# First mixer of a two-layer encoder: residual kept by feature, out-projection from high and low parts

**Profiler page.** How to read it: one execution, slowest core, us unless ns; L and a number is a source line. 1 busy time by engine, 2 the same in 40 slices (tenths; PEclk the granted TensorE clock), 3 DMA queues, 4 the chain that set the end, 5 groups by cost and what they waited for, 6 DMA issues and landing times.

```text
span 721.6 us, 11143 instructions
## 1 busy us (share of the span) xinstructions
PE 627.9 (87%) x4744; PEld 393.6 (55%) x4744; DVE 253.5 (35%) x586; ACT 175.8 (24%) x359; POOL 47.5 (7%) x31
## 2 busy tenths in 40 slices
PE   2999999996899999699689999999789996777874
PEld 2798998355567465266234345668547473235331
DVE  4256335124123322221324488932323221211214
ACT  4664440023101001001003346832311010001003
POOL 1222220000000000000000550000000000000000
PEclk9999999997999999999999999999899998899799
DMA  9982334994799999999999434049999999999994
GB/s 299 315 275 87 118 117 143 392 416 156 276 424 408 407 424 422 422 423 424 421 397 377 165 142 143 34 149 421 406 397 422 423 423 421 426 421 422 424 404 177
DMA packets 56878, 233.85 MB, mean 324 GB/s; under 512 B 12338, under 2 KB 12644, under 8 KB 35316
## 3 DMA queue, kind: packets, MB, share of 16 engines
q1 hardware_dynamic: 53984, 232.87, 81.0%
q10 hardware_dynamic: 2836, 0.17, 0.3%
HBM read 231.96 MB, written 1.05 MB: 323 GB/s over the span
## 4 chain that ended last, share of the span: by engine, by line
PE 64%; SPq 13%; DMA 13%; DVE 5%; ACT 2%; issue 2%; ACTq 1%; POOL 0%; DVEq 0%; POOLq 0%
PE bank L1832 10%; SPq L392 8%; DMA ring<-in_moe_w_gate 7%; PE bank L1921 6%; PE bank L1897 5%; PE bank L1870 5%; PE bank L1533 5%; PE bank L1535 4%; PE bank L1534 4%; PE bank L1884 4%; PE bank L1986 4%; PE bank L1738 4%; DMA ring<-in_moe_w_up 4%; SPq L389 4%; PE bank L1994 2%; SPq L395 2%
## 5 line engine op out<-in xcount | busy, mean ns | idle before, releaser
L1832 PE MATMUL bank<-ring,hnT 128*32 128x256 f32 (+1 forms) x1480 | 128.4, 425 | 35.3 <-DMA ring<-in_moe_w_up 13.2
L1832 PEld LDWEIGHTS bank<-ring,hnT 128*32 128x32 f32 x1480 | 64.9, 118 | 79.3 <-issue 37.2
L1921 PE MATMUL bank<-moe_scratch 128*128 128x512 f32 (+1 forms) x160 | 78.7, 615 | 3.7 <-DVE moe_scratch L1304 2.0
L1272 DVE TENSOR_TENSOR h<-bank,h 128x512 f32<-128x512 f32 (+1 forms) x80 | 55.1, 689 | 49.5 <-PE bank L1921 49.5
L1870 PE MATMUL bank<-ring,moe_scratch 128*32 128x512 f32 x404 | 58.6, 596 | 0.9 <-ACT moe_scratch L793 0.5
L1897 PE MATMUL bank<-sel,hn 128*128 128x256 f32 x240 | 59.1, 405 | 0.0
L1897 PEld LDWEIGHTS bank<-sel,hn 128*128 128x128 f32 x240 | 58.0, 337 | 0.0
L1533 PE MATMUL bank<-hnT_hi,mix_hi 128*128 128x272 f32 x192 | 56.9, 296 | 0.9 <-DVE mix_lo L325 0.9
L1535 PE MATMUL bank<-hnT_lo,mix_hi 128*128 128x272 f32 x192 | 55.3, 288 | 0.0
L1534 PE MATMUL bank<-hnT_hi,mix_lo 128*128 128x272 f32 x192 | 55.1, 287 | 0.0
L1289 DVE TENSOR_TENSOR moe_scratch<-moe_scratch,bank 128x256 f32<-128x256 f32 x16 | 6.7, 421 | 136.3 <-ACT moe_scratch L791 136.3
(11 more groups left out here) (293 smaller groups left out, 875.0 us busy)
## 6 DMA issues: line engine op xcount, KB each, us to landing
ring<-in_moe_w_gate SPq DMA_DIRECT2D x45, 1024.0 KB, 25.3
ring<-in_moe_w_down SPq DMA_DIRECT2D x44, 1024.0 KB, 17.6
ring<-in_moe_w_up SPq DMA_DIRECT2D x41, 1024.0 KB, 25.4
ring<-in_sc_w_in SPq DMA_DIRECT2D x12, 1024.0 KB, 13.4
tail<-in_moe_w_up SPq DMA_DIRECT2D x7, 1024.0 KB, 24.8
ring<-in_moe_w_gate SPq DMA_DIRECT2D x13, 512.0 KB, 6.8
ring<-in_moe_w_up SPq DMA_DIRECT2D x13, 512.0 KB, 8.5
ring<-in_moe_w_down SPq DMA_DIRECT2D x13, 512.0 KB, 17.8
```

The lines of the kernel that those rows point to most:

```text
L1272: nc.vector.tensor_tensor(hh, B[[7, 4][k % 2]][0:n, :], hh, ALU.add).then_inc(sem(f"h_added{l}"), 1)
L1832: return mm(bank[at, :], xT[:, c, mine], right, start=(c == 0), stop=(c == KC - 1))
L1921: mm(B[[7, 4][k % 2]][0:m, :], selgT[:, TILE_AT[t]:TILE_AT[t] + m], y[:, half, :], start=True, stop=True).then_inc(sem(f"sc_ps{l}"), 1)
```

**Starting point.**

| | before |
|---|---|
| time, median of 3 runs | 722.62 us (721.44 to 724.89) |
| the profiled execution | 723.4 us, span 721.6 us |
| TensorE busy | 627.9 us (87%) |
| VectorE, ScalarE, GpSimd busy | 253.5, 175.8, 47.5 us |
| moved by DMA | 233.85 MB, mean 324 GB/s |
| DMA busy by slices of 18 us | 126 to 162 us 9 tenths, to 180 us 4, to 198 us 7, to 397 us 9 in each |
| chain that ended last, by engine | PE 64%, SPq (issue queue) 13%, DMA 13%, DVE 5% |

**Reference program.**

```python
h = concat([meta, x])                                  # 272 x 1024
hn = rms_norm(h, norm_mix[0])
y_a, y_b = conv_head(hn @ w_in), gla_head(hn @ w_in)   # 272 x 512 each
h = h + concat([y_a, y_b]) @ w_out                     # out-projection, 1024 x 1024
xt = rms_norm(h, norm_ffn[0])
g_logits, e_logits = xt @ w_group + b_group, xt @ w_expert + b_expert
# best group of 4, best 2 of its 8 experts; gates from softmax
out = sum(gates[:, e] * ((silu(xt @ w_gate[e]) * (xt @ w_up[e])) @ w_down[e]) for e in range(32))
h = h + out
```

**Change tried.**

- The input tiles are transposed as they come, by feature, and kept as `hT`. Their inverse root mean squares go on a diagonal and are spread by a matmul with ones; VectorE then scales by feature and makes the low parts, ScalarE the high parts. The first gain is loaded by feature, as 1024 single elements, and so is the router's.
- The out-projection runs by feature as 64 split products for all 272 tokens (`out_block`), from the high and low parts of the head outputs and of `w_out`. VectorE adds each 128 features into `hT`; the router's products run on those sums between the blocks. The squares are taken by feature and summed by matmuls with ones.
- Behind the logits, `hT` is turned into token rows in PSUM (`token_major`). ScalarE copies them scaled into `hn`, then unscaled into `h`.
- The three matmuls of the decay gates stand between parts of another product, and the attention heads' output is gated between the steps of the convolution. GpSimd makes three more of the low parts, and the low part of the attention heads' output.
- Expert units 8 and 9 and unit 0 are loaded behind the whole out-projection.

The core of the diff:

```diff
-    NSPLIT = [len(MIX0_COLS), len(MIX1_COLS)]
+    NSPLIT = [len(MIX0_COLS) + 2, len(MIX1_COLS)]
...
-            for i in (3, 4, 8, 9):
+            for i in (3, 4):
                 unit(0, i)
-            sp.wait_ge(sem("ybT_ev"), 3)
-            sp.wait_ge(sem("ya_ready"), 4)
+            sp.wait_ge(sem("yb_lo"), 3)
+            sp.wait_ge(sem("ya_ready"), 1)
             for i in range(10, 18):
                 unit(0, i)
             wait_mix_read(sp, 0, NMIX[0] - 2)
             for i in (5, 6):
                 unit(0, i)
-            sp.wait_ge(sem("out_meta"), 2)
-            unit(0, 0)
             wait_mix_read(sp, 0, NMIX[0] - 1)
-            for i in (7, 20):
+            for i in (0, 7, 8, 9, 20):
                 unit(0, i)
...
+                act.dma_start(gain_mix0[:, :], A["norm_mix"][0].rearrange("(c p) -> p c", p=P)).then_inc(sem("gain_in"), 16)
...
 # GpSimd
-            for u in range(2, 2 * NSPLIT[0], 2):
+            for u in range(0, 14, 2):
                 low_mix(pool, nc.gpsimd, 0, u)
+            for t in (1, 2, 0):
+                cols = slice(TILE_AT[t], TILE_AT[t] + TILE_N[t])
+                pool.wait_ge(sem("y_hi"), t if t else 3)
+                nc.gpsimd.tensor_tensor(yb_lo[:, :, cols], rsT[:, :, cols], yb_hi[:, :, cols].bitcast(f32), ALU.subtract).then_inc(sem("yb_lo"), 1)
+            low_mix(pool, nc.gpsimd, 0, 14)
+            pool.wait_ge(sem("hnT_ps"), KC + 1 + 3)
+            pool.wait_ge(sem("logitsT_ps"), 1)
+            pool.memset(hn[:, 0, :], 0.0).then_inc(sem("pool_step"), 1)
...
 # ScalarE
             round_mix(0, 5, 1)
-            for half in range(2):
-                act.wait_ge(sem("proj_ps"), PROJ["out0"] + 3 + half)
-                nc.scalar.activation(y[:, half, :], B[[0, 3][half]][:, :], ACT.Copy).then_inc(sem("parts"), 1)
+            round_mix(0, 6, 0)
+            for i, t in enumerate((1, 2, 0)):
+                cols = slice(TILE_AT[t], TILE_AT[t] + TILE_N[t])
+                act.wait_ge(sem("y_raw"), i + 1)
+                nc.scalar.activation(yb_hi[:, :, cols], rsT[:, :, cols], ACT.Copy).then_inc(sem("y_hi"), 1)
+            round_mix(0, 6, 1)
+            act.wait_ge(sem("y_raw"), 3 + 4)
+            act.wait_ge(sem("proj_ps"), PROJ["ab"] + 4)
+            nc.scalar.activation(hnT_hi[:, 0:4, :], conv[:, :, :], ACT.Copy).then_inc(sem("y_hi"), 1)
+            round_mix(0, 7, 0)
+            round_mix(0, 7, 1)
...
+                    for t in tiles:
+                        m = TILE_N[t]
+                        if t == 0:
+                            act.wait_ge(sem("pool_step"), 5)
+                        for half in range(2):
+                            last = nc.scalar.activation(hn[0:m, t, half * W:half * W + W], B[TOKEN_BANK[t][half]][0:m, :], ACT.Copy,
+                                                        scale=stats[0:m, n, 3, t:t + 1])
+                        last.then_inc(sem("hn_ready"), 1)
+                    for t in tiles:
+                        tokens_out(t)
...
 # VectorE
+                def scaled(c):
+                    dve.wait_ge(sem("hT_ready"), KC + 1)
+                    nc.vector.scalar_tensor_tensor(hn32[:, c, :], B[0][:, 0:T], gain_mix0[:, c:c + 1], hT[:, c, :], ALU.mult, ALU.mult).then_inc(sem("hn_ready"), 1)
+                def low(c):
+                    dve.wait_ge(sem("hnT_act"), c + 1)
+                    nc.vector.tensor_tensor(hnT_lo[:, c, :], hn32[:, c, :], hnT_hi[:, c, :].bitcast(f32), ALU.subtract).then_inc(sem("hnT_dve"), 1)
...
-                nc.vector.tensor_tensor(hh, got[0:n, :], hh, ALU.add).then_inc(sem("h_mixed0"), 1)
+            def mixed(m):
+                dve.wait_ge(sem("proj_ps"), PROJ["out0"] + m + 1)
+                nc.vector.tensor_tensor(hT[:, m, :], B[OUT0_BANK[m]][:, 0:T], hT[:, m, :], ALU.add).then_inc(sem("hT_ready"), 1)
...
 # TensorE
-            out_tile(0, 1, B[7])
-            out_tile(0, 2, B[4])
-            out_meta(0, B[0])
-            out_meta(1, B[3])
-            out_meta_sum(0, B[5])
-            out_tile(1, 1, B[6])
-            out_meta_sum(1, B[1])
-            out_tile(1, 2, B[2])
+            def out_block(b, half, blocks):
+                w = mix_weights(0, b)
+                for m in blocks:
+                    for c in range(4 * half, 4 * half + 4):
+                        right = features(c - 4, 0, T) if half else head_features(c)
+                        last = split_product(B[OUT0_BANK[m]][:, 0:T], w(c, m % 4 * P, (m % 4 + 1) * P), right, c == 0, c == KC - 1)
+                    if half:
+                        last.then_inc(sem("proj_ps"), 1)
+                return last
+            def route_pair(m):
+                pe.wait_ge(sem("hT_ready"), KC + 1 + m + 2)
+                mm(B[6][0:36, 0:T], w_route[0][:, m, :], hT[:, m, :], start=(m == 0), stop=(m == KC - 2))
+                return mm(B[6][64:100, 0:T], w_route[0][:, m + 1, :], hT[:, m + 1, :], start=(m == 0), stop=(m == KC - 2))
+            pe.wait_ge(sem("yb_lo"), 3)
+            out_block(6, 0, range(0, 4)).then_inc(sem("mix_used"), 1)
+            pe.wait_ge(sem("ya_ready"), 1)
+            out_block(6, 1, range(0, 4))
+            out_block(7, 0, range(4, 8)).then_inc(sem("mix_used"), 1)
+            pe.wait_ge(sem("w_route"), 4)
+            route_pair(0)
+            route_pair(2)
+            out_block(7, 1, range(4, 7))
+            route_pair(4)
+            out_block(7, 1, range(7, 8))
+            route_pair(6).then_inc(sem("logitsT_ps"), 1)
+            pe.wait_ge(sem("sq_added"), 6)
+            pe.wait_ge(sem("h_sq"), KC)
+            for t in range(3):
+                at = slice(TILE_AT[t], TILE_AT[t] + P)
+                place = SQUARES[:, 4 * t:4 * t + 4]
+                mm(place, sq_sum[:, at], ones[:, 0:4], start=True, stop=False)
+                last = mm(place, sq_part[1][:, at], ones[:, 0:4], start=False, stop=True)
+            last.then_inc(sem("logits_ps"), 1)
+            def token_major():
+                for t in (1, 2, 0):
+                    m = TILE_N[t]
+                    if t == 0:
+                        pe.wait_ge(sem("norm_var"), upto(1) + 3)
+                    for c in range(KC):
+                        last = nc.tensor.transpose(B[TOKEN_BANK[t][c // 4]][0:m, c % 4 * P:(c % 4 + 1) * P], hT[:, c, TILE_AT[t]:TILE_AT[t] + m], ident)
+                    last.then_inc(sem("hnT_ps"), 1)
```

More of the change, by code:

```diff
@@ L118, in build_program @@
         ROW = [2, 1, 0]
+        hT = rows[:, 3 * D:3 * D + KC * T].rearrange("p (c n) -> p c n", c=KC)
         with ExitStack() as plain:
@@ L167, in build_program @@
         slots += [spare[:, i * UNIT:(i + 1) * UNIT] for i in range(2)]
-        gain_first = slots[HOME + 1][:, UNIT - D:UNIT]
+        sq_part = [sel[:, :, :, :].rearrange("p a b c -> p (a b c)")[:, T * i:T * i + T] for i in range(2)]
         gain_last = slots[RING_ORDER[1][GAIN_AT]][:, 0:D]
@@ L218, in build_program @@
         yb = kend
-        v = hn[:, 0:3, 0:W]
+        v = h[:, 0:3, 0:W]
+        hn32 = scratch[:, spent[0] - 48 - 2048 - 2048 - 3 * W - 8 * T:][:, 0:KC * T].rearrange("p (c n) -> p c n", c=KC)
+        squared = [la[:, :, :].rearrange("p a b -> p (a b)")[:, 0:D]] + [state[:, 4 * i:4 * i + 4, :, :].rearrange("p a b c -> p (a b c)") for i in range(2)]
+        ones_first = early[:, 7 * 256 + 64:7 * 256 + 192]
+        diag = early[:, 0:2 * P].rearrange("p (t n) -> p t n", t=2)
+        diag_meta = early[0:NM, 2 * P:2 * P + NM]
         spent[0] = 0
@@ L284, in upto @@
             return sum(len(t) for t in NORM_TILES[:n])
[L286 to L293, removed]
+        HN_BEFORE = [0, KC, KC + 6, KC + 6, KC + 8]
+        HNT_BEFORE = KC
+        TURNED_BEFORE = KC + 1 + 3
+        MIX_READ = [[("k", 2), ("v", 4), ("r", 4), ("ax", 4), ("ac", 4), ("ab", 4), ("out0", 4), ("out0", 8)],
                     [("kv", 3), ("q1", 2), ("q2", 2), ("out1", 2), ("out1", 4)]]
@@ L304, in mix_unit @@
             return 2 * (l * NSPLIT[0] + b) + half
-        MIX_POOL = [mix_unit(0, 0, 0) + u for u in range(2, 2 * NSPLIT[0], 2)]
+        MIX_POOL = [mix_unit(0, 0, 0) + u for u in range(0, 2 * NSPLIT[0], 2)]
         def mix_buf(u):
@@ L622, in norm, with first_high, round_mix @@
                     return
[L623 to L632, removed]
-                    for half in range(2):
[L634 to L638, removed]
+                if n == 0:
+                    for i, t in enumerate(tiles):
+                        squares(i, t)
+                    act.wait_ge(sem("norm_var"), 3)
+                    nc.scalar.activation(stats[:, 0, 2, :], stats[:, 0, 1, :], ACT.Sqrt).then_inc(sem("norm_std"), 3)
+            def first_high(chunks):
+                for c in chunks:
+                    act.wait_ge(sem("hn_ready"), c + 1)
+                    nc.scalar.activation(hnT_hi[:, c, :], hn32[:, c, :], ACT.Copy).then_inc(sem("hnT_act"), 1)
+            def round_mix(l, b, half, parts=(0, 1)):
                 u = 2 * b + half
@@ L650, in round_mix @@
```

(199 more changed lines are left out.)

214 lines of the change are left out of this document (110 added, 104 removed).

**Estimate beforehand.** TensorE was taken to bound the kernel up to the out-projection's end, then a serial routing chain, then weight transfers for the experts. 722.6 less 11, plus 1, gave 712.5 us, range 707 to 719.

**After the run.** Slower: a run takes 0.63% more time than it did.

The changed kernel takes 727.35 us (median of seven runs), against 722.61 us for the kernel before beside it, also of seven: ratio 1.0063, 95% interval 1.0046 to 1.0079. It is slower by 4.7 us. One of the seven runs of the changed kernel took 1230.79 us; it counts as a slow run, and the ratio leaves it out. The profiled execution took 727.5 us, its span is 725.4 us.

A forecast was written before the change was run, and what follows sets the result against it.

The forecast's parts named there:

- the start: Ahead of the out-projection: scaling and splitting by feature is longer on VectorE, the transposes earlier; no net cost was entered.
- within 1 us: At the start: the wait for the second low part, at 24.20 us before, should stay within 1 us.
- minus 1 to 2: Behind the logits: transposes, a fill and raw copies delay scaling, exponentials and the first gathers' copies, giving back 1 to 2 us.
- A gain of 11 us: From out-projection start to finished logits: about 28 us instead of 39.2, a gain of 11.
- The price of a split product: In the out-projection: three passes start every 0.38 us, so 64 split products take 24.3 us.
- the router's eight products: In the out-projection: the router's eight 272-column products add an estimated 1.8 us.
- The last sum and the squares: At the projection's end: the last sum, its square and the reduction behind it add an estimated 2 us.
- what lies behind follows the start of the experts: In the experts, bound by weight transfers: slots come free earlier by the same 10 us, so the gain lasts.
- The rival: Out-projection: four blocks each wait about 4 us for out-weights' parts, late slots delay experts; ends at 727; slower had 0.04.

**Why the prediction was wrong.**

Forecast was 712.5 us, faster; measured were 727.35 us, slower by 0.63%.

- **The main cause: two waits that the change adds, ahead of the out-projection and behind it, cost 8.6 and 4.7 us, and the faster projection gains only 8.7.** The projection started at 132.96 us instead of 124.32; from there to the folding of the logits, the small matmul that ends them, it took 30.5 us instead of 39.2; fold to first gather took 12.7 us instead of 8.0. 8.6 - 8.7 + 4.7 = 4.6 us; the measured loss is 4.7. That the sum fits so well is partly luck, as these are numbers of one profile: in one with the same instructions up to the projection it started 7.2 us late. With the gain loaded in runs of 8 values, the unscaled copies ahead of the scaled ones and the first low part of the weights back on VectorE, the kernel took 719.68 us beside 723.96 for the kernel before (ratio 0.9945). That kernel shows what the waits cost and does not replace the changed one, because its gain values lie at other features.
- **The step that failed first: the start was put at nothing.** The prediction saw that scaling by feature is longer on VectorE and that the transposes come earlier, let them cancel, and priced only TensorE's wait for the second low part, "within 1 us". That wait stayed so (0.73 us, 0.43 before), but all that leads up to it came late, and the sum has no term for that. The second half of the first in-projection's weights, which waits for its low part, was first used 7.8 us late, at 31.97 us instead of 24.20. The largest part was a load of 4 KB: the first gain, fetched as 1024 single elements on ScalarE's own queue. The second issue behind it lasted 2.40 us (0.65 before), and ScalarE, which has to issue all its loads before it computes, squared its first tile at 13.15 us instead of 9.05. With the gain fetched in runs of 8 values (which puts them at other features) the issue took 0.59 us, that half came 4.3 us earlier (2.9 against another profile of the same load) and the kernel took 723.7 us, level with the kernel before (ratio 1.0001). The Trainium skill, DMA: Bandwidth & Descriptors, under Rules for kernel authors, says that a non-contiguous last dimension lowers to one descriptor per element. The packets on ScalarE's queue agree: 4020 with single elements, 3124 with runs in the first 30 us, 896 fewer, which is 1024 less 128.
- **In the same step, GpSimd's new work was taken as free.** VectorE's first subtraction of two tensors in SBUF, 2.30 us instead of 0.42, ended 0.3 us behind GpSimd's subtraction; the two scalings just ahead of it, with one tensor in PSUM, took 0.91 us together beside the same GpSimd instruction. With GpSimd's instruction taken away it took 0.44 us and the first in-projection came about 1.2 us earlier. The Trainium skill, SBUF — State Buffer, under Summary: rules for kernel authors, states that when a VectorE instruction has two SBUF inputs while the GpSimd instruction reads SBUF, the second to issue blocks until the first has finished. The traces here agree (2.30 us beside GpSimd, 0.44 without). Before the change the subtraction read one input from PSUM, and GpSimd was idle beside it. What is left of the late start, 2.5 us with all three edits (26.66 against 24.20), is by the timeline the longer chain by feature itself: it waits for the squares of all three tiles, a diagonal and a matmul, then takes 16 VectorE steps. No run takes that chain apart.
- **The second step that failed: "minus 1 to 2" behind the logits.** It measured 4.7; some 1.6 of them, an estimate from the profile with the unscaled copies first, are the lower granted clock of this profile in the fold and the transposes. The prediction counted the turning and the fill, but let the raw (unscaled) copies delay only the exponentials and the copies behind the gather. The first gather writes the PSUM banks that the raw tokens lie in, so it waits for those copies too: 6.16 us idle, released by them. Transposes, 0.96 us of fill, 3.53 us of scaled and 2.96 us of raw copies stood in one row. With the raw copies moved into the time of the transposes and the fill, the gather came 8.2 us behind the fold and the kernel took 724.68 us.
- **Mis-sized: the projection.** A gain of 11 us was forecast, 8.7 measured. The price of a split product held (0.38 us from one to the next, forecast 0.38). Two thirds of the 2.3 us go with a wait of 1.33 us for the low part of the convolution's output (1.6 us in the distances between starts), and the rest with the router's eight products, which took about 2.6 us where 1.8 were estimated. The last sum and the squares took about 2 us, as estimated.
- **Right: what lies behind follows the start of the experts.** The first expert product came 4.7 us late and the time rose by 4.7; with all three edits it came 5.1 us early against the kernel before, and the median fell by 4.3 (723.96 to 719.68).
- **The rival came out near the time, 727 us, and was wrong in its reason.** The rival had the four blocks of the projection wait about 4 us each for the weights' high and low parts, and the slots emptied last delay the experts. TensorE waited for no weight part there; its one longer wait, 1.33 us, was for the convolution's output. The first expert product started right behind the matmuls that count the experts' load, and in the experts TensorE waited for weights 40.8 us in all, against 41.5 before.

**What to carry to other kernels.**

Price a rewrite at its two seams first: what must now be ready before the faster part can start, and what its result must still go through before the next stage can read it, one chain at a time, with the buffers that the next stage overwrites. A load's bytes do not say what it costs the engine that issues it; look at the length of the issues behind it, and keep loads of single elements off the queue of an engine whose first instruction is awaited. Before work is moved to GpSimd, look at what VectorE reads meanwhile.

**What the runs showed of the hardware that was not expected.**

- Behind a load of 4 KB in 1024 single elements the second DMA issue on the same queue lasted 2.40 us (0.59 with 128 runs), and the engine that issues was held for 2.9 to 4.3 us in all: its first instruction came at 10.20, 10.73 and 11.62 us in three profiles with the same loads, and at 7.29 with 128 runs.
- VectorE's four steps of the convolution's first tap, SBUF to SBUF, took 5.49 us beside a GpSimd subtraction of 4.73 us, in the changed kernel at 121.5 us. In the kernel before, with GpSimd idle, they took 1.18 us, and the eight steps behind them 3.51 us (5.69 in the changed kernel, beside the low part of the attention heads' output on GpSimd). The convolution's output is finished later by these 6.5 us, and the wait of 1.33 us in the projection probably comes from there; that was not tried.
- The granted clock behind the projection differed between profiles that hold the same TensorE instructions up to there: the 24 transposes took 2.82 us with raw copies first and 5.36 us with the gain in runs, where the window from 160 to 165 us had 0.50, the lower of its two levels (1.2 GHz, against 2.4; with raw copies first it had 1.00). In the 5 us ahead of that window TensorE was busy for 4.51 and 4.47 us, at a mean clock of 1.00 and 0.93, so its work there does not tell the two apart. What sets the clock was not tried.
